# Attention of a hybrid decoder trunk: the products of probabilities and values wait for the pair of heads and alternate between the two halves of TensorE's columns

## The chip, the cores and the metric

The kernel runs on one NeuronCore of a Trainium2 chip. The metric is the device time of one execution in microseconds (us), lower is better.

## What is computed

A decoder trunk of two layers on 512 tokens of width 1024, all in 32-bit floats. Each layer has three token mixers with 6, 6 and 4 heads, then a feed-forward part (dense in the first layer, eight experts with the best two per token in the second) and a gated embedding. The change touches only the mixers. For each of the 16 heads of a layer it is causal attention:

```python
s = jnp.einsum('bhqd,bhkd->bhqk', qi, k) * scale          # 512 queries, 512 keys
s = jnp.where(k_pos[None, :] <= q_pos[:, None], s, -jnp.inf)
pr = jax.nn.softmax(s, axis=-1)
return jnp.einsum('bhqk,bhkd->bhqd', pr, v)               # v: 512 keys x 64
```

"Fox" heads (0 to 5) add a decay to the logits, "dilated" heads (0 to 5) add a mask with three windows, "latent" heads (0 to 3) take queries and keys of width 96 from small latent projections. Every head's values are 64 wide.

## The kernel before

There is no scheduler: each engine has its own program, written out in the order in which it runs, and waits on counters (semaphores) of the others. The functions called `attention` exist three times, for TensorE (PE, line 866), ScalarE (ACT, line 1438) and VectorE (DVE, line 1928), and walk through the same heads and the same plan.

For head h, TensorE does this, in order. `scores(h+1)` (L874) makes the logits of the next head, four blocks of queries with 128, 384, 256 and 512 keys. Then come steps of filler work: an entry of the plan says how many, first the lead, then one number after each block. A step is three products 128x128 by 512 (L822, L823, L824: a product in which both operands are split in a high and a low part). Eight steps are one unit of the projections that the next mixer needs, and each unit waits for its weights (ACT and POOL split them in two parts) and for a free bank. `turn_probs(h, kb)` (L886) transposes the probabilities of key block kb, 4, 3, 2 and 1 tiles of 128x128 for kb 0 to 3, into PSUM bank 4 (kb even) or 5 (kb odd). ScalarE's `even_block` (L1452) and VectorE's `odd_block` (L1961) copy these banks into the buffer `pt` in SBUF, which has room for one head. `values(h, kb)` (L899) multiplies the 64 columns of values with (4 - kb) x 128 columns of `pt` and adds up in bank 6: an even head writes partitions 0 to 63, an odd head 64 to 127. One such product is two instructions, two passes over the same columns, as are all the products with plain 32-bit operands.

So the places of `values` in a head are three: kb 0 between the fill after block 1 and `turn_probs(h, 2)`; kb 1 ahead of `turn_probs(h, 3)`; kb 2 and kb 3 together at the head's end. After kb 3 the counter `pv_done` goes up: the copies of the next head wait for it, since they overwrite `pt`, and after an odd head ScalarE takes bank 6 as `o_hi` (L1472) and VectorE the rest as `o_lo` (L1981).

VectorE's order in head h is `normalise(h)` (L1950, L1954), `maxima(h+1)` (L1938), the filler's work, block 1, more filler, block 3, filler, and after an odd head `o_lo`. ScalarE's is filler, block 0, filler, two of the exponentials of head h+1 (L1445), block 2, filler, the other two exponentials, filler. The dilated heads are filled with `latent_step`: its steps 27, 33 to 36 and 41 hold two small norms (a root on ScalarE, a reciprocal L1892 and products L1908, L1902 on VectorE, roundings L1436 on ScalarE), its steps 48 to 63 the latent projections, each with a rotation (L976) that VectorE finishes (L1920, L1922, L1925) and that the next product waits for. Steps 0 to 15 lie in dilated head 0, 16 to 26 in head 1, 27 to 37 in head 2, 38 to 48 in head 3, 49 to 58 in head 4, 59 to 65 in head 5.

Of the kernel before, what the change touches and what calls it, by code (L numbers as in the profile page):

```python
# [14 lines left out]
P = 128  # L15
D = 1024
T = 512
# [264 lines left out]
def build_trunk(nc, a, out):  # L282
    with ExitStack() as ctx:
# [29 lines left out]
        def at(name, shape, dt, offset):  # L313
            return nc.alloc_sbuf_tensor_at(name, shape, dt, offset=offset)


        h_hi, h_lo = at("h_hi", [P, KC, T], F32R, at_h), at("h_lo", [P, KC, T], F32R, at_h + 16384)
        pt = at("pt", [P, 10 * P], F32, at2)
        q_d = at("q_d", [P, 3, T], F32, at2 + 5120)
        k_d = at("k_d", [P, 3, T], F32, at2 + 11264)  # L320
        kept_at = (at0 + 61440, at0 + 63488, at0 + 59392) + tuple(at2 + 5120 + 2048 * n for n in range(6))
# [469 lines left out]
        def _(pe):  # L791
# [71 lines left out]
                    last = nc.tensor.transpose(ps[:, dst_bank, b * P:(b + 1) * P], src[:, b * P:(b + 1) * P], ident)  # L863
                return last

            def attention(q, k, v, heads, fill, plan, started=None):

                def scores(h):
                    for qb in QB_ORDER:
                        bank, c = SCORE_AT[qb]  # L870
                        n = (qb + 1) * P
                        if c == 0:
                            pe.wait_ge(s_taken, t.s_taken.now(back=2))
                        last = nc.tensor.matmul(ps[:, bank, c:c + n], q(h)[:, qb * P:(qb + 1) * P], k(h)[:, 0:n], start=True, stop=True)  # L874
                        if qb:
                            last.then_inc(s_done, t.s_done.inc())
                            t.s_taken.add()

                def turn_probs(h, kb):
                    taken = t.pt_odd if kb % 2 else t.pt_even  # L880
                    pe.wait_ge(taken.sem, taken.now())
                    for qb in QB_ORDER if kb == 0 else range(kb, TB):
                        if kb == 0:
                            pe.wait_ge(p_ready, t.p_ready.next())
                        at_col = prob_at(qb) + kb * P
                        last = nc.tensor.transpose(ps[:, 4 + kb % 2, (qb - kb) * P:(qb - kb + 1) * P],  # L886
                                                   probs[:, h % 2, at_col:at_col + P], ident)
                    last.then_inc(t_done, t.t_done.inc())
                    taken.add()

                def values(h, kb):
                    if kb == 0 and h == 0:
                        pe.wait_ge(v_ready, t.v_ready.now())
                    taken = t.pt_odd if kb % 2 else t.pt_even
                    pe.wait_ge(taken.sem, taken.now())
                    if kb == 0 and h % 2 == 0:
                        pe.wait_ge(olo_ready, t.olo_ready.now())
                    n, o = (TB - kb) * P, kb * TB * P - kb * (kb - 1) // 2 * P
                    last = nc.tensor.matmul(ps[h % 2 * HD:(h % 2 + 1) * HD, 6, kb * P:T], v(h, kb), pt[:, o:o + n],  # L899
                                            start=(kb == 0), stop=(kb == TB - 1), skip_group_check=True)  # L900
                    if kb == TB - 1:
                        last.then_inc(pv_done, t.pv_done.inc())

                scores(0)
                if started:
                    started()
                for h in range(heads):
                    lead, after0, after1, after2, after3 = plan[h]
                    if h + 1 < heads:
                        scores(h + 1)  # L910
                    fill(lead)
                    turn_probs(h, 0)
                    fill(after0)
                    turn_probs(h, 1)
                    fill(after1)
                    values(h, 0)
                    turn_probs(h, 2)
                    fill(after2)
                    values(h, 1)
                    turn_probs(h, 3)  # L920
                    fill(after3)
                    values(h, 2)
                    values(h, 3)
                    if h % 2:
                        t.olo_ready.add()

            def filler(step):

                at_step = [0]

                def fill(n):
                    for _ in range(n):
                        step(at_step[0])
                        at_step[0] += 1
                return fill
# [118 lines left out]
            for l in range(DEPTH):  # L1054
# [14 lines left out]
                for j in range(3):  # L1069
                    product(ps[:, (3, 7, 6)[j], :], next_unit(), block_cols(KC), h_hi, h_lo).then_inc(unit_done, t.unit_done.inc())  # L1070
                    if j:
# [3 lines left out]
                pe.wait_ge(negd_landed, 16 * (l + 1))  # L1075
                pe.wait_ge(qrow_ready, t.qrow_ready.next())
                attention(lambda h: q_all[0:HD + 1, h, :], lambda h: k_all[0:HD + 1, h, :],
                          lambda h, kb: v_all[:, kb, h * HD:(h + 1) * HD], FOX_HEADS, filler(dil_step), FOX_PLAN, lambda: fox_turned(2))

                pe.wait_ge(rope_ready, t.rope_ready.now())  # L1080
                attention(lambda h: q_d[h % 2 * HD:(h % 2 + 1) * HD, h // 2, :], lambda h: k_d[h % 2 * HD:(h % 2 + 1) * HD, h // 2, :],
                          lambda h, kb: v_d[:, kb, h * HD:(h + 1) * HD], DIL_HEADS, filler(latent_step), DIL_PLAN)

                t.k_ready.add(MLA_HEADS)
                pe.wait_ge(rope_ready, t.rope_ready.now())
                pe.wait_ge(k_ready, t.k_ready.now())
                attention(lambda h: q_m[0:QK_M, h, :], lambda h: k_m[0:QK_M, h, :],
                          lambda h, kb: v_m[:, kb, h * HD:(h + 1) * HD], MLA_HEADS, filler(kept_step), MLA_PLAN)
                pe.wait_ge(s_taken, t.s_taken.now())
                pe.wait_ge(gate_kept, t.gate_kept.now())  # L1090

# [277 lines left out]
        def _(act):  # L1369
# [68 lines left out]
            def attention(heads, chunk0, filled, plan):  # L1438
# [6 lines left out]
                        A(probs[part], probs[part], ACT.Exp, bias=sneg[:, s, qb:qb + 1],  # L1445
                          accum_out=ssum[:, s, qb:qb + 1]).then_inc(exp_done, t.exp_done.inc())

                def even_block(kb):
                    act.wait_ge(t_done, t.t_done.next())
                    act.wait_ge(pv_done, t.pv_done.now())  # L1450
                    n, o = (TB - kb) * P, kb * TB * P - kb * (kb - 1) // 2 * P
                    A(pt[:, o:o + n], ps[:, 4, 0:n], ACT.Copy).then_inc(pt_even, t.pt_even.inc())  # L1452
                    t.t_done.add()
                    if kb == TB - 2:
                        t.pv_done.add()

                exponentials(0, QB_ORDER)
                for h in range(heads):
                    lead, after0, after1, after2, after3 = plan[h]
                    filled(lead)  # L1460
                    even_block(0)
                    filled(after0 + after1)
                    if h + 1 < heads:
                        exponentials(h + 1, QB_ORDER[:2])
                    even_block(2)
                    filled(after2)
                    if h + 1 < heads:
                        exponentials(h + 1, QB_ORDER[2:])
# [367 lines left out]
        def _(dve):  # L1836
# [91 lines left out]
            def attention(heads, chunk0, kind, filled, plan, started=None):  # L1928
# [24 lines left out]
                        part = (slice(None), s, slice(prob_at(qb), prob_at(qb + 1)))  # L1953
                        V.tensor_scalar(probs[part], probs[part], srec[:, s, qb:qb + 1], None, ALU.mult).then_inc(p_ready, t.p_ready.inc())  # L1954

                def odd_block(kb):
                    t.t_done.add()
                    dve.wait_ge(t_done, t.t_done.next())
                    dve.wait_ge(pv_done, t.pv_done.now())
                    n, o = (TB - kb) * P, kb * TB * P - kb * (kb - 1) // 2 * P  # L1960
                    V.tensor_copy(pt[:, o:o + n], ps[:, 5, 0:n]).then_inc(pt_odd, t.pt_odd.inc())  # L1961
                    if kb == TB - 1:
                        t.pv_done.add()

                maxima(0)
# [2 lines left out]
                for h in range(heads):  # L1968
# [2 lines left out]
                    if h + 1 < heads:  # L1971
                        maxima(h + 1)
                    filled(lead + after0)
                    odd_block(1)
                    filled(after1 + after2)
                    odd_block(3)
                    filled(after3)
                    if h % 2:
                        dve.wait_ge(ohi_ready, t.ohi_ready.next())
# [438 lines left out]
```

## Time and profile before

| | us |
|---|---|
| median of three runs | 2311.54 |
| lowest, highest | 2311.09, 2311.95 |
| profiled execution | 2313.63 |
| its span, first to last instruction | 2311.8 |

The profile is of one execution. A row of a timeline has the start, the length and the engine; "x2" merges two instructions of one line that follow without a gap, and its shape is that of the first. Matmuls are pipelined and their ends are modelled, so that one is still "running" when the next has begun: what an instruction costs is the distance from its start to the start of the next. PE is TensorE's matmul, DVE VectorE, ACT ScalarE, POOL GpSimd. A bracket at the end of a row is the time that the engine was idle before it, and who ended it.

### The profile page before, as it was taken

To read this page: it belongs to the slowest core of one execution; us is meant where nothing else is said; L and a number is where in the kernel's file an instruction comes from. 1 tells how busy PE (TensorE), PEld (TensorE's weight loads), DVE (VectorE), ACT (ScalarE), POOL (GpSimd) and SP (SyncE) were. 2 spreads that over 40 slices of the span, in tenths; PEclk is the share of its full clock that TensorE was granted. 3 is DMA by queue.
4 is the path that set the end of the run, shared out by engine and by line. 5 is a ranking of instruction groups with operands and counts; after the bars stand their busy time and mean duration, and the time that the engine had idled before them with its cause. 6 is when DMAs were issued, how large, how long until landed. Compare 5 with 4: busy or idle time off the path is not lost.

```text
span 2311.8 us, 29933 instructions
## 1 busy us (share of the span) xinstructions
PE 2145.8 (93%) x10992; PEld 1754.6 (76%) x10993; DVE 786.7 (34%) x1526; ACT 714.7 (31%) x1144; POOL 549.2 (24%) x257
## 2 busy tenths in 40 slices
PE   5999899998999999879998999988999999999857
PEld 3766467876888887657664678768999999999845
DVE  6553631255220224573546312551101111111144
ACT  4433444333651332543334433331000000000034
POOL 1322123433443443223221234411000000000012
PEclk8999999999999999989999999988999999999979
DMA  4311112332332332213211133226899999989722
GB/s 106 83 46 48 42 42 71 97 91 82 91 105 86 93 108 90 64 48 82 55 44 37 46 82 95 87 92 178 235 262 250 247 239 245 264 234 246 201 75 72
DMA packets 513135, 275.03 MB, mean 119 GB/s; under 512 B 22294, under 2 KB 505110, under 8 KB 513058
## 3 DMA queue, kind: packets, MB, share of 16 engines
q1 hardware_dynamic: 508770, 259.30, 41.6%
q0 software_dynamic: 4288, 14.71, 2.0%
q8 instruction: 47, 0.77, 0.1%
q14 instruction: 30, 0.25, 0.0%
HBM read 264.51 MB, written 9.44 MB: 119 GB/s over the span
## 4 chain that ended last, share of the span: by engine, by line
PE 81%; DVE 7%; issue 5%; ACT 4%; DMA 1%; POOL 1%; DVEq 0%; ACTq 0%; POOLq 0%; SPq 0%
PE ps L1185 25%; PE ps L822 15%; PE ps L824 15%; PE ps L823 15%; PE ps L899 3%; PE ps L874 3%; PE ps L886 2%; DVE rstd L1892 1%; DVE tmp L2375 1%; POOL w_lo L720 1%; ACT w_hi L1409 1%; DVE tmp L1908 1%; DMA x_tok<-in_x_dram 1%; PE ps L963 0%; DVE h_lo L1902 0%
## 5 line engine op out<-in xcount | busy, mean ns | idle before, releaser
L720 POOL TENSOR_TENSOR w_lo<-w_raw,w_hi 128x1024 fp32r<-128x1024 f32 (+3 forms) x211 | 515.4, 2443 | 1130.8 <-ACT w_hi L1409 1130.8
L822 PE MATMUL ps<-h_hi,w_hi 128*128 128x512 f32 x1240 | 516.2, 416 | 68.7 <-DVE h_lo L1902 36.3
L824 PE MATMUL ps<-h_hi,w_lo 128*128 128x512 f32 x1240 | 491.9, 397 | 0.0
L823 PE MATMUL ps<-h_lo,w_hi 128*128 128x512 f32 x1240 | 491.7, 397 | 0.0
L1409 ACT ACTIVATE w_hi<-w_raw 128x1024 fp32r<-128x1024 f32 (+1 forms) x211 | 242.4, 1150 | 580.7 <-PE ps L824 580.6
L822 PEld LDWEIGHTS ps<-h_hi,w_hi 128*128 128x128 f32 x1240 | 239.6, 193 | 136.3 <-issue 67.0
L1185 PE MATMUL ps<-hg,ring_a 128*128 128x160 f32 x2048 | 287.4, 301 | 1.0 <-DVE hg L2299 1.0
L1185 PEld LDWEIGHTS ps<-hg,ring_a 128*128 128x128 f32 x2048 | 282.8, 191 | 1.2 <-issue 1.1
L824 PEld LDWEIGHTS ps<-h_hi,w_lo 128*128 128x128 f32 x1240 | 237.7, 192 | 52.0
L823 PEld LDWEIGHTS ps<-h_lo,w_hi 128*128 128x128 f32 x1240 | 238.8, 193 | 50.0 <-issue 5.7
L2281 DVE TENSOR_TENSOR ga<-silu,ps 128x160 f32<-128x160 f32 x88 | 28.2, 321 | 357.3 <-PE ps L1185 357.3
L767 POOL DMA_DIRECT2D y_rows<-rows_out x8 | 4.8, 598 | 580.6 <-DVE rest_out L2293 580.6
L1699 ACT ACTIVATE silu<-ps 128x160 f32<-128x160 f32 x88 | 26.8, 304 | 368.8 <-PE ps L1185 368.8
L1185 PE MATMUL ps<-hg,ring_b 128*128 128x160 f32 x768 | 108.2, 299 | 0.0
L1185 PEld LDWEIGHTS ps<-hg,ring_b 128*128 128x128 f32 x768 | 105.6, 190 | 0.0
L1185 PE MATMUL ps<-ga,ring_b 128*128 128x160 f32 x704 | 99.1, 300 | 0.5 <-DVE ga L2281 0.5
L1185 PE MATMUL ps<-ga,ring_a 128*128 128x160 f32 x704 | 96.9, 299 | 0.0
L1185 PEld LDWEIGHTS ps<-ga,ring_b 128*128 128x128 f32 x704 | 96.1, 190 | 1.1 <-DVE ga L2281 0.7
L1185 PEld LDWEIGHTS ps<-ga,ring_a 128*128 128x128 f32 x704 | 96.1, 190 | 0.0
L1961 DVE COPY pt<-ps 128x384 f32<-128x384 f32 x64 | 27.0, 422 | 170.3 <-PE ps L886 170.3
L886 PEld LDWEIGHTS ps<-const,probs 128*128 128x128 f32 x320 | 39.9, 143 | 58.8 <-issue 51.5
L1888 DVE TENSOR_TENSOR rstd<-rstd,sq 128x512 f32<-128x512 f32 x42 | 67.4, 1605 | 34.9 <-ACT sq L1415 34.8
(271 smaller groups left out, 2630.1 us busy)
## 6 DMA issues: line engine op xcount, KB each, us to landing
w_raw<-in_w_in_dram SPq DMA_DIRECT2D x92, 512.0 KB, 3.7
ring_a<-in_w_exp_gate_dram SPq DMA_DIRECT2D x64, 512.0 KB, 4.9
ring_a<-in_w_exp_up_dram SPq DMA_DIRECT2D x64, 512.0 KB, 4.8
ring_b<-in_w_exp_down_dram SPq DMA_DIRECT2D x32, 704.0 KB, 6.5
ring_a<-in_w_exp_down_dram SPq DMA_DIRECT2D x32, 704.0 KB, 7.9
ring_b<-in_w_exp_gate_dram SPq DMA_DIRECT2D x24, 512.0 KB, 5.7
ring_b<-in_w_exp_up_dram SPq DMA_DIRECT2D x24, 512.0 KB, 5.5
w_raw<-in_w_ffn_gate_dram SPq DMA_DIRECT2D x22, 512.0 KB, 3.8
```

The costliest lines, as they stand in the source:

```text
L720: nc.gpsimd.tensor_tensor(w_lo[:, s, 0:n * width], w_raw[:, s, 0:n * width], w_hi[:, s, 0:n * width].bitcast(F32), ALU.subtract).then_inc( ...
L822: nc.tensor.matmul(dst, wh, hi[:, k, :], start=(first and i == 0), stop=False)
L823: nc.tensor.matmul(dst, wh, lo[:, k, :], start=False, stop=False)
L824: matmul = nc.tensor.matmul(dst, wl, hi[:, k, :], start=False, stop=(last and i == n - 1))
L874: last = nc.tensor.matmul(ps[:, bank, c:c + n], q(h)[:, qb * P:(qb + 1) * P], k(h)[:, 0:n], start=True, stop=True)
L886: last = nc.tensor.transpose(ps[:, 4 + kb % 2, (qb - kb) * P:(qb - kb + 1) * P], probs[:, h % 2, at_col:at_col + P], ident)
L899: last = nc.tensor.matmul(ps[h % 2 * HD:(h % 2 + 1) * HD, 6, kb * P:T], v(h, kb), pt[:, o:o + n], start=(kb == 0), stop=(kb == TB - 1), sk ...
L1185: last = nc.tensor.matmul(ps[:, bank, 0:CAP], ring[slot][:, k * P:(k + 1) * P], acts[:, k, :], start=(k == 0), stop=(k == chunks - 1))
L1409: A(w_hi[:, s, 0:n], w_raw[:, s, 0:n], ACT.Copy).then_inc(hi_done, t.hi_done.inc())
L1888: V.tensor_tensor(rstd[:], rstd[:], sq[:, s, :], ALU.add).then_inc(sum_ready, t.sum_ready.inc())
L1961: V.tensor_copy(pt[:, o:o + n], ps[:, 5, 0:n]).then_inc(pt_odd, t.pt_odd.inc())
L2281: V.tensor_tensor(ga[:, f, :], silu[:, f % 2, :], ps[:, (2 * f + 1) % UNIT_BANKS, 0:CAP], ALU.mult)\
```

## The change

For an even head the two copying engines no longer write to `pt` but to a second place, `twin`. It lies in memory that is free at that time: for pair c the chunk c of `o_hi` and of `o_lo` (which that pair fills only at its end), and a third piece for block 2. TensorE leaves out `values` in the even head. In the odd head, at the same three places, it multiplies first the even head's block (PSUM partitions 0 to 63, the lower half of the columns of the array) and then the odd head's (64 to 127, the upper half). The copies of the odd head no longer wait for the even head's products; `pv_done` is counted once a pair. No DMA is added or moved. The arguments `chunk0` (0, 3, 6) number the pairs.

```diff
+        pt_cols = [sum(TB - b for b in range(kb)) * P for kb in range(TB)]
+        twin_rest = (at0 + 12288,) * 3 + (at0 + 8192, at2 + 5120, at2 + 5120) + (at1 + 10240,) * 2
+        twin = []
+        for c in range(KC):
+            wide = at(f"twin_a{c}", [P, T], F32, at0 + 2048 * c)
+            both = at(f"twin_b{c}", [P, T], F32, at0 + 16384 + 2048 * c)
+            rest = at(f"twin_c{c}", [P, 2 * P], F32, twin_rest[c])
+            twin.append((wide[:], both[:, 0:3 * P], rest[:], both[:, 3 * P:T]))
+
+        def pt_block(chunk, h, kb):
+            if h % 2 == 0:
+                return twin[chunk][kb]
+            return pt[:, pt_cols[kb]:pt_cols[kb] + (TB - kb) * P]
...
-                def values(h, kb):
-                    if kb == 0 and h == 0:
+                def values(pair, kb):
+                    if kb == 0 and pair == 0:
                         pe.wait_ge(v_ready, t.v_ready.now())
                     taken = t.pt_odd if kb % 2 else t.pt_even
                     pe.wait_ge(taken.sem, taken.now())
-                    if kb == 0 and h % 2 == 0:
+                    if kb == 0:
                         pe.wait_ge(olo_ready, t.olo_ready.now())
-                    n, o = (TB - kb) * P, kb * TB * P - kb * (kb - 1) // 2 * P
-                    last = nc.tensor.matmul(ps[h % 2 * HD:(h % 2 + 1) * HD, 6, kb * P:T], v(h, kb), pt[:, o:o + n],
-                                            start=(kb == 0), stop=(kb == TB - 1), skip_group_check=True)
+                    for h in (2 * pair, 2 * pair + 1):
+                        last = nc.tensor.matmul(ps[h % 2 * HD:(h % 2 + 1) * HD, 6, kb * P:T], v(h, kb), pt_block(chunk0 + pair, h, kb),
+                                                start=(kb == 0), stop=(kb == TB - 1), skip_group_check=True)
                     if kb == TB - 1:
                         last.then_inc(pv_done, t.pv_done.inc())
...
                     fill(after1)
-                    values(h, 0)
+                    if h % 2:
+                        values(h // 2, 0)
                     turn_probs(h, 2)
                     fill(after2)
-                    values(h, 1)
+                    if h % 2:
+                        values(h // 2, 1)
                     turn_probs(h, 3)
                     fill(after3)
-                    values(h, 2)
-                    values(h, 3)
                     if h % 2:
+                        values(h // 2, 2)
+                        values(h // 2, 3)
                         t.olo_ready.add()
...
-                def even_block(kb):
+                def even_block(h, kb):
                     act.wait_ge(t_done, t.t_done.next())
                     act.wait_ge(pv_done, t.pv_done.now())
-                    n, o = (TB - kb) * P, kb * TB * P - kb * (kb - 1) // 2 * P
-                    A(pt[:, o:o + n], ps[:, 4, 0:n], ACT.Copy).then_inc(pt_even, t.pt_even.inc())
+                    A(pt_block(chunk0 + h // 2, h, kb), ps[:, 4, 0:(TB - kb) * P], ACT.Copy).then_inc(pt_even, t.pt_even.inc())
                     t.t_done.add()
-                    if kb == TB - 2:
+                    if kb == TB - 2 and h % 2:
                         t.pv_done.add()
...
-                def odd_block(kb):
+                def odd_block(h, kb):
...
-                    n, o = (TB - kb) * P, kb * TB * P - kb * (kb - 1) // 2 * P
-                    V.tensor_copy(pt[:, o:o + n], ps[:, 5, 0:n]).then_inc(pt_odd, t.pt_odd.inc())
-                    if kb == TB - 1:
+                    V.tensor_copy(pt_block(chunk0 + h // 2, h, kb), ps[:, 5, 0:(TB - kb) * P]).then_inc(pt_odd, t.pt_odd.inc())
+                    if kb == TB - 1 and h % 2:
                         t.pv_done.add()
```

## Rows read from the trace of the kernel before

**Rows 1.** The page: the span, and busy time by engine.
```profile
span 2311.8 us, 29933 instructions
PE 2145.8 (93%) x10992; PEld 1754.6 (76%) x10993; DVE 786.7 (34%) x1526; ACT 714.7 (31%) x1144; POOL 549.2 (24%) x257
```

**Rows 2.** Busy time by stretch (fox, dilated, latent heads; first layer); then granted clock, DMA.
```profile
97.00:193.00 96.00, 95.36 (x406) 62.39 (x405) 49.03 (x145) 37.02 (x84) 23.36 (x10) 1.00 0.20 53
193.00:303.00 110.00, 97.68 (x374) 58.35 (x374) 55.92 (x153) 49.29 (x103) 18.08 (x9) 0.95 0.14 38
303.00:361.00 58.00, 58.00 (x252) 39.92 (x252) 18.47 (x82) 22.31 (x53) 13.74 (x7) 1.00 0.21 55
```

**Rows 3.** Timeline of TensorE in fox head 0 of the first layer.
```profile
109.40 0.39 PE L824 MATMUL ps<-h_hi,w_lo 128*128 128x512 f32 x1
109.63 0.60 PE L886 MATMUL ps<-const,probs 128*128 128x128 f32 x4
...
110.30 0.39 PE L823 MATMUL ps<-h_lo,w_hi 128*128 128x512 f32 x1
...
110.76 1.02 PE L963 MATMUL ps<-tmp,const 128*128 128x512 f32 x2
111.62 0.49 PE L886 MATMUL ps<-const,probs 128*128 128x128 f32 x3
...
113.10 0.40 PE L824 MATMUL ps<-h_hi,w_lo 128*128 128x512 f32 x1
113.43 1.07 PE L899 MATMUL ps<-pt,v_all 128*64 128x512 f32 x2
...
114.94 0.39 PE L823 MATMUL ps<-h_lo,w_hi 128*128 128x512 f32 x1
...
115.87 0.40 PE L824 MATMUL ps<-h_hi,w_lo 128*128 128x512 f32 x1
...
117.39 0.40 PE L823 MATMUL ps<-h_lo,w_hi 128*128 128x512 f32 x1
117.62 0.40 PE L824 MATMUL ps<-h_hi,w_lo 128*128 128x512 f32 x1
...
118.75 0.81 PE L874 MATMUL ps<-k_all,q_all 65*128 65x128 f32 x3
```

**Rows 4.** Groups by line and shape, 97 to 361 us: count, busy us, mean ns.
```profile
L963 PE MATMUL ps<-tmp,const 128*128 128x512 f32 x12 | 6.1, 592 | 0.0
```

**Rows 5.** Timeline of ScalarE and VectorE, dilated heads 2 and 3.
```profile
246.80 0.36 ACT L1452 ACTIVATE pt<-ps 128x256 f32<-128x256 f32 x1
247.18 1.28 ACT L1423 ACT_TABLE_LOAD   x1
...
250.98 0.71 ACT L1445 ACTIVATE probs<-probs,sneg 128x512 f32<-128x512 f32 x1
...
255.82 3.34 DVE L1892 RECIPROCAL rstd<-rstd 128x512 f32<-128x512 f32 x1
...
261.18 0.58 ACT L1452 ACTIVATE pt<-ps 128x512 f32<-128x512 f32 x1
```

**Rows 6.** Timeline of TensorE, dilated head 3: the first of its values.
```profile
261.81 1.97 PE L899 MATMUL ps<-pt,v_d 128*64 128x512 f32 x2 [3.43 <-ACT pt L1452]
```

**Rows 7.** The stretch that follows (columns as in rows 2).
```profile
261.80:263.70 1.90, 1.89 (x2) 0.29 (x2) 0.73 (x2) 0.94 (x4) 0.00 (x0) 0.50 0.02 4
```

**Rows 8.** Timeline of TensorE, dilated head 4.
```profile
285.18 0.47 PE L822 MATMUL ps<-ck_hi,w_hi 128*128 128x512 f32 x1 [3.41 <-DVE q_m L1925]
...
286.42 1.97 PE L899 MATMUL ps<-pt,v_d 128*64 128x512 f32 x2
...
292.10 0.50 PE L822 MATMUL ps<-ck_hi,w_hi 128*128 128x512 f32 x1 [0.45 <-DVE q_m L1925]
```

**Rows 9.** Timeline of TensorE at the end of fox head 5.
```profile
191.44 0.66 PE L863 MATMUL ps<-const,tmp 128*128 128x128 f32 x4 [0.64 <-ACT tmp L1498]
```

**Rows 10.** Timeline of VectorE: the probabilities of fox head 5 are made ready.
```profile
180.39 1.27 DVE L1954 TENSOR_SCALAR probs<-probs,srec 128x128 f32<-128x128 f32 x4
```

**Rows 11.** Timeline of TensorE: the first transpose of fox head 5.
```profile
183.55 0.27 PE L886 MATMUL ps<-const,probs 128*128 128x128 f32 x1
```

More of the change, by code:

```diff
@@ L864, in turn, with attention @@
                 return last
-            def attention(q, k, v, heads, fill, plan, started=None):
+            def attention(q, k, v, heads, chunk0, fill, plan, started=None):
                 def scores(h):
@@ L1077, in _ @@
                 attention(lambda h: q_all[0:HD + 1, h, :], lambda h: k_all[0:HD + 1, h, :],
-                          lambda h, kb: v_all[:, kb, h * HD:(h + 1) * HD], FOX_HEADS, filler(dil_step), FOX_PLAN, lambda: fox_turned(2))
+                          lambda h, kb: v_all[:, kb, h * HD:(h + 1) * HD], FOX_HEADS, 0, filler(dil_step), FOX_PLAN, lambda: fox_turned(2))
                 pe.wait_ge(rope_ready, t.rope_ready.now())
                 attention(lambda h: q_d[h % 2 * HD:(h % 2 + 1) * HD, h // 2, :], lambda h: k_d[h % 2 * HD:(h % 2 + 1) * HD, h // 2, :],
-                          lambda h, kb: v_d[:, kb, h * HD:(h + 1) * HD], DIL_HEADS, filler(latent_step), DIL_PLAN)
+                          lambda h, kb: v_d[:, kb, h * HD:(h + 1) * HD], DIL_HEADS, 3, filler(latent_step), DIL_PLAN)
                 t.k_ready.add(MLA_HEADS)
@@ L1087, in _ @@
                 attention(lambda h: q_m[0:QK_M, h, :], lambda h: k_m[0:QK_M, h, :],
-                          lambda h, kb: v_m[:, kb, h * HD:(h + 1) * HD], MLA_HEADS, filler(kept_step), MLA_PLAN)
+                          lambda h, kb: v_m[:, kb, h * HD:(h + 1) * HD], MLA_HEADS, 6, filler(kept_step), MLA_PLAN)
                 pe.wait_ge(s_taken, t.s_taken.now())
@@ L1460, in attention @@
                     filled(lead)
-                    even_block(0)
+                    even_block(h, 0)
                     filled(after0 + after1)
@@ L1464, in attention @@
                         exponentials(h + 1, QB_ORDER[:2])
-                    even_block(2)
+                    even_block(h, 2)
                     filled(after2)
@@ L1973, in attention @@
                     filled(lead + after0)
-                    odd_block(1)
+                    odd_block(h, 1)
                     filled(after1 + after2)
-                    odd_block(3)
+                    odd_block(h, 3)
                     filled(after3)
```

## The prediction

> **What bounds the kernel now.** I read the page first: TensorE is busy 93% of the span, no other engine more than 34% [rows 1]. That is an average, so the second view is busy time by stretch over the three groups of heads. In the fox heads TensorE is busy 95.4 of 96 us and in the latent heads all of 58; in the dilated heads it stands still for 12.3 of 110 us, while VectorE is at about half everywhere [rows 2]. The second layer has the same stretches. So in 10 of the 16 heads of a layer an instruction less on TensorE is time won, and in the six dilated ones it has to be asked, wait by wait, who ends it. What follows behind the heads is dense products again and shifts as a whole.
>
> **What a head's values cost now.** The timeline of TensorE in one head shows it from start to start [rows 3]. Ahead of any values, L824 at 109.40, four transposes and one L822 lead to L823 at 110.30: 0.90 us. A transpose is 0.11 (four last 0.60, three 0.49). With values in between and two transposes it is 113.10 to 114.94, 1.84 us, where 0.90 - 2 x 0.11 = 0.68 would be due: kb 0 costs 1.16. With one transpose it is 115.87 to 117.39, 1.52 against 0.57: kb 1 costs 0.95. At the head's end 117.62 to 118.75 is 1.13 against 0.23, the distance of one product (109.40 to 109.63): kb 2 and 3 cost 0.90. Together 3.01 us a head.
>
> Of that the passes are this much: a plain 32-bit product of 512 columns lasts 1.02 for its two passes and 0.592 for one [rows 3, 4], so a pass takes 0.43. A head has 512 + 384 + 256 + 128 = 1280 columns, two passes: 2 x 1280/512 x 0.43 = 2.15. The other 3.01 - 2.15 = 0.86 us is entry and exit at three places: the first pass comes 0.33 after L824 in place of 0.23, and its own distance to the second is 1.07 - 0.59 = 0.48 in place of 0.43 [rows 3, 4].
>
> **What the change takes off in a pair.** Three places of six go, 0.86 us, where TensorE is the bound. The added work at the three that stay is the even head's passes, 2.15, and five changes of column half: one each for kb 0 and kb 1, three for kb 2 and 3.
>
> The trace has no product that runs beside one of the other half, so I bound it. One end: the passes stay one after another, nothing is won. The other: a pass of one half starts together with the last pass of the other. Instructions start in order, low, low, high, high, so at each change only one pass lies beside another: 0.43 at kb 0, 0.32 at kb 1, and at kb 2 and 3, where four products stand in a row, 0.21 twice; 1.17 in all. The start of weights costs 0.05 (0.48 - 0.43) at some four of them, which leaves 0.98. I take this end, for these reasons. A value product uses 64 of 128 columns and writes other partitions of the bank than its neighbour. And the columns can be read fast enough: the split products take 512 columns of 32 bits each 0.23 us, a plain pass takes the same bytes in 0.43 [rows 3], so two plain passes at once ask for about what is delivered already. A regular pair thus gives 0.86 + 0.98 = 1.84 us, or 0.86 without overlap. Six pairs of a layer are regular (three fox, the first dilated, two latent): 12 x 1.84 = 22.1 us.
>
> The Trainium skill bears on both halves of this (TensorEngine Tiling (Array Packing), Key Properties): changing the tiling mode drains TensorE, and different tiles of a mode can load weights and multiply in parallel. The trace agrees on the first, with 0.10 and 0.05 at the entry; no row here shows the second.
>
> **The second dilated pair (heads 2 and 3) gives nothing.** Its odd head waits 3.43 us for ScalarE's copy of block 0 [rows 6]. Followed back, this is a chain without TensorE [rows 5]: block 2 of head 2 copied at 246.80 without a pause, then a table load, a root, another load and the exponentials to 251.7, on VectorE the probabilities and maxima, the reciprocal of 3.34 at 255.82, then the norm's products, and the copy at 261.18, which stands behind the roundings in ScalarE's order. Head 2's values run beside that chain. Taking them away makes TensorE arrive 3 us earlier and wait some 6.4 us; the chain ends when it did. But they are now done after the wait: + 2.15 - 0.98 = + 1.17 us a layer, - 2.3 us of gain for both (- 4.3 without overlap). The clock is granted at 0.50 (1.2 GHz) behind the wait [rows 7] and will be so again, after a longer idle time; I take the loss as unchanged.
>
> **The third dilated pair (heads 4 and 5).** Head 4's kb 0 follows a wait of 3.41 and runs at the low clock, 286.42 to 288.31 [rows 8]. Without it the next steps fall in that stretch and take double, so the rotation L976 comes only some 1.1 us sooner instead of 1.9, and with it the wait at 292.10. kb 1 (0.95) lies between the rotation and that wait and is swallowed: the wait grows from 0.45 to 1.4. kb 2 and 3 (0.90) are behind it and count. So head 4 gives 2.0, head 5 takes 1.17: + 0.8 a layer, 1.7 for both (- 0.3 without overlap).
>
> **The end of fox head 5.** TensorE waits 0.64 for ScalarE [rows 9]; kb 1 stands ahead of it and grows by 0.38 (0.64 without overlap), which fits in the wait. I counted that growth at full price above, so 0.8 comes back (1.3).
>
> **What costs nothing.** The copies are as many and as long as before and go to another address; their waits on `pv_done` become weaker. In an even head `turn_probs(h, 2)` now meets the wait for block 0's copy where `values` met it, two steps behind: the copy had been long there. Behind a shorter even head the probabilities of the next must be ready sooner. The tightest place is fox head 5: they end at 181.66, the first transpose is at 183.55 [rows 10, 11]; kb 2 and 3 of head 4 are gone from in front of it, VectorE's last block too comes earlier, and 1.9 - 0.9 = 1 us at least is left. If that cover went, the price would be what is missing, up to 0.9 us a pair. The stall at the start of the dilated heads hangs on their first scores and moves with them.
>
> **Sum.** 22.1 - 2.3 + 1.7 + 0.8 = 22.3 us less than the profiled span of 2311.8. The span agrees with the median, 2311.54, to 0.3 us; 1.8 us of the profiled execution lie outside its span, and the sum leaves them alone. On the median: 2311.5 - 22.3 = 2289.2, so 2289.
>
> **Rivals.**
> (a) The halves do not overlap, so that the alternation in the title does nothing, and only the merging of places pays: 12 x 0.86 - 4.3 - 0.3 + 1.3 = 7.0 us, 2304.5. For it: no row shows an overlap, and in kb 2 and 3 products follow at full distance. Against it: the half-used columns and the reading rate above.
> (b) The halves do not overlap and each change costs c, since the array must at least partly empty. 16 pairs x 5 changes = 80 c. The gain of 7.0 is gone at c = 0.09; over 0.2% (4.6 us) is lost from c = 0.145. The nearest price is that of an entry from the split products, 0.10 + 0.05 = 0.15: 7.0 - 12 = - 5.0, 2316.5. If the pipeline empties fully, it is what a pass lasts beyond its distance, 0.592 - 0.43 = 0.16, and the 0.05: 0.21, 16.8 us, 2321.3. Against it: entries change the shape of the array and these do not. It decides at the five changes inside the odd head.
> (c) The changes hide all but the weight load, c = 0.05: 7.0 - 4.0 = 3.0 us, 2308.5, within 0.2%. The Trainium skill has a rule that would do this (TensorE: Matmul & The Clock Gate, The mechanism): weights load under a running product only if the row groups differ, and here both halves use all rows; no row here shows a load for the other half.
>
> **Chances.** The forecast 0.55, partial overlap included; (a) 0.24; (c) and milder cases of (b) 0.10; (b) beyond 0.145 0.08; a gain beyond the forecast 0.03, above all if with head 2 shorter POOL's splitting gets out of the way of VectorE's chain. Faster by over 0.2%: 0.82; within 0.2% (about what a measurement of this kernel can tell from no change): 0.10; slower: 0.08. The range goes from full overlap of 1.17 a pair (16 x 0.19 = 3 us more, and 2 for a shorter chain: 2284) to just beyond (a): 2306.
>
> **What would show it.** In a fox odd head the high half's first pass should start about 0.05 after the low half's second, not 0.43; kb 0 should span three passes, about 1.3 us, not 1.7. Even heads should show no L899, and no new idle time at L886. The wait at dilated head 3 should be 6 to 6.5 us, that at 292.10 about 1.4, the one at the end of fox head 5 near 0.2. The prediction is wrong if the starts stay 0.43 apart (a), if they are wider (b), or if the chain behind the long wait moves.

## The result, and the profile after

| | before | changed |
|---|---|---|
| median | 2311.32 us (4 runs) | 2276.82 us (4 runs) |
| lowest, highest | 2309.80, 2311.95 | 2275.02, 2280.49 |
| ratio, 95% interval | | 0.9849 [0.9837, 0.9862] |
| span of the profiled execution | 2311.8 | 2276.3 |

The change takes 34.5 us off, 1.5%. The forecast was 22.3 us (2289, range 2284 to 2306): the right direction, but too small, and the time lies below the range.

The page of the changed kernel, against [rows 1]:

```profile
span 2276.3 us, 29933 instructions
PE 2102.6 (92%) x10992; PEld 1746.0 (77%) x10993; DVE 786.9 (35%) x1526; ACT 714.4 (31%) x1144; POOL 550.2 (24%) x257
```

The work is the same in number, and TensorE is "busy" 43 us less. Busy time by stretch for the three groups of heads, against [rows 2]:

```profile
97.00:185.00 88.00, 87.36 (x406) 61.81 (x406) 48.22 (x144) 36.96 (x83) 22.36 (x11) 1.00 0.22 60
185.00:290.00 105.00, 88.67 (x360) 56.48 (x358) 56.45 (x152) 46.87 (x99) 18.24 (x8) 0.91 0.15 39
```

In the fox heads TensorE is as full as before. In the dilated heads it now stands still 16.3 us, 4 more than before, and the granted clock is 0.91 in place of 0.95. The timeline of TensorE in fox head 1, the first with products of a pair (L913 is what L899 was, L836 to L838 the split products, L900 the transposes, L888 the scores), against [rows 3]:

```profile
127.96 0.40 PE L838 MATMUL ps<-h_hi,w_lo 128*128 128x512 f32 x1
128.28 0.64 PE L913 MATMUL ps<-twin_a,v_all 128*64 128x512 f32 x1
128.29 0.64 PE L913 MATMUL ps<-pt,v_all 128*64 128x512 f32 x1
128.76 0.59 PE L913 MATMUL ps<-twin_a,v_all 128*64 128x512 f32 x1
128.77 0.59 PE L913 MATMUL ps<-pt,v_all 128*64 128x512 f32 x1
129.29 0.44 PE L900 MATMUL ps<-const,probs 128*128 128x128 f32 x2
...
133.68 0.43 PE L913 MATMUL ps<-twin_c,v_all 128*64 128x256 f32 x1
133.69 0.43 PE L913 MATMUL ps<-pt,v_all 128*64 128x256 f32 x1
133.95 0.38 PE L913 MATMUL ps<-twin_c,v_all 128*64 128x256 f32 x1
133.95 0.38 PE L913 MATMUL ps<-pt,v_all 128*64 128x256 f32 x1
```

`twin` is the even head's block (low half), `pt` the odd head's (high half). The high half's first pass starts 0.01 us after the low half's first, not after its second. Both then go on in step, pass by pass. From L838 to the transposes it is 1.33 us, exactly what one head alone took (113.10 to 114.43 in the kernel before). So the odd head pays for two heads what it paid for one.

Where the time goes can be read pair by pair, from the start of the pair's first transpose to that of the next pair's (the last latent pair is cut off at its second head), in us:

| pair | layer 1: before, changed, gain | layer 2: before, changed, gain |
|---|---|---|
| fox 1 | 31.86, 28.82, 3.04 | 31.87, 28.82, 3.05 |
| fox 2 | 31.18, 28.14, 3.04 | 31.18, 28.14, 3.04 |
| fox 3 | 35.92, 32.12, 3.80 | 35.21, 32.16, 3.06 |
| dilated 1 | 30.92, 27.13, 3.79 | 30.03, 27.15, 2.88 |
| dilated 2 | 37.79, 39.45, - 1.65 | 37.83, 39.36, - 1.53 |
| dilated 3 | 39.76, 41.13, - 1.37 | 39.81, 37.44, 2.37 |
| latent 1 | 31.30, 28.21, 3.09 | 31.30, 28.21, 3.09 |
| latent 2 | 11.80, 8.67, 3.13 | 11.80, 8.67, 3.13 |

The gains add up to 35.96; the spans differ by 35.5. That the two are so near is in part chance: outside the heads the profiles differ as well. The first head's first transpose starts at 109.63 before and only at 112.03 in the changed kernel, which had 6.8 us of low clock ahead of it (from 51.6) where the kernel before had none at that place, another 2.3 us are lost between the two layers, and some 4.3 us are won behind the second layer's heads. A regular pair gains 3.04 to 3.13, the first dilated one of layer 2 only 2.88. The two entries near 3.8 hold one stretch of low clock, 3.4 us from 207.0, that the profile of before had there and this one not.

In the second dilated pair the long wait has moved and split, seen in the waits of TensorE from 185 to 290 us (total, times, longest):

```profile
PE ps L836 <- DVE q_m L1940: 7.3, 4, 3.4
PE ps L913 <- ACT pt L1467: 5.0, 1, 5.0
...
PE ps L900 <- DVE probs L1969: 1.2, 1, 1.2
PE ps L900 <- DVE twin_b L1975: 0.7, 1, 0.7
```

Before it was one wait of 3.43 [rows 6]; now 5.0 + 1.2 + 0.7 = 6.9. Most of that is TensorE arriving 3 us sooner. But the chain of the other engines has grown too: head 2's first transpose starts 11.27 us earlier than in the kernel before (228.24 and 239.51), head 3's first values only 10.36 us (251.45 and 261.81), so 0.9 us are lost in between. Timelines of ScalarE, VectorE and POOL at that place show why, first in the kernel before:

```profile
252.90 1.06 ACT L1409 ACTIVATE w_hi<-w_raw 128x1024 fp32r<-128x1024 f32 x1 [1.11 <-PE ps L824]
254.03 1.85 POOL L720 TENSOR_TENSOR w_lo<-w_raw,w_hi 128x768 fp32r<-128x768 f32 x1 [11.41 <-ACT w_hi L1409]
255.02 0.89 DVE L1945 TENSOR_SCALAR sneg<-smax 128x4 f32<-128x4 f32 x1
```

Then in the changed kernel:

```profile
240.43 1.05 ACT L1425 ACTIVATE w_hi<-w_raw 128x1024 fp32r<-128x1024 f32 x1
...
240.77 2.89 DVE L1969 TENSOR_SCALAR probs<-probs,srec 128x128 f32<-128x128 f32 x4
...
245.37 0.17 DVE L1960 TENSOR_SCALAR sneg<-smax 128x4 f32<-128x4 f32 x1
245.45 3.35 DVE L1907 RECIPROCAL rstd<-rstd 128x512 f32<-128x512 f32 x1
```

```profile
241.55 1.82 POOL L734 TENSOR_TENSOR w_lo<-w_raw,w_hi 128x768 fp32r<-128x768 f32 x1 [10.20 <-ACT w_hi L1425]
```

The four multiplications of `normalise` take 2.89, in layer 2 as well, where they take 1.27 in most heads [rows 10] and at most 1.71 in any other; they end just after POOL's splitting of the weights does (243.37). Before, ScalarE's half of that split waited for TensorE's unit (1.11 us, released by L824); now the unit is done in time and ScalarE does not wait, so POOL's half comes sooner and falls on `normalise` instead of on the maxima. The price was not nothing before either: the small product behind the maxima (`sneg`) took 0.89 us under POOL's work and takes 0.17 now. So the chain pays 2.89 - 1.27 = 1.62 more and 0.72 less, which are the 0.9 us.

The low clock behind the waits is the other loss. Two stretches, columns as in [rows 2]:

```profile
249.60:256.40 6.80, 4.95 (x13) 1.74 (x13) 2.47 (x4) 4.06 (x9) 0.00 (x0) 0.50 0.00 1
276.90:290.50 13.60, 11.80 (x34) 7.78 (x32) 3.79 (x10) 5.26 (x12) 0.00 (x0) 0.50 0.09 27
```

The clock was granted at half for 6.8 and for 13.6 us, where the kernel before had 3.4 behind each of its waits. The second stretch is what the third dilated pair of layer 1 lost; in layer 2, where the heads do the same work, it was 3.4 long and the pair gained 2.37.

### The profile page after: what moved, and what is told of

It is laid out like the page before. It is cut to its first block, busy times and chain, and to the rows that moved or that the text cites. A ratio compares the mean times of both kernels' runs of the same rounds, so it can differ in the third digit from the quotient of the medians.

```text
span 2276.3 us, 29933 instructions
## 1 busy us (share of the span) xinstructions
PE 2102.6 (92%) x10992; PEld 1746.0 (77%) x10993; DVE 786.9 (35%) x1526; ACT 714.4 (31%) x1144; POOL 550.2 (24%) x257
## 4 chain that ended last, share of the span: by engine, by line
PE 80%; DVE 7%; issue 6%; ACT 4%; DMA 1%; POOL 1%; DVEq 0%; ACTq 0%; POOLq 0%; SPq 0%
PE ps L1201 25%; PE ps L836 15%; PE ps L838 15%; PE ps L837 15%; PE ps L888 3%; PE ps L913 2%; PE ps L900 2%; DVE rstd L1907 1%; DVE tmp L2389 1%; POOL w_lo L734 1%; ACT w_hi L1425 1%; DVE tmp L1923 1%; DMA x_tok<-in_x_dram 1%; PE ps L979 0%; PE ps L877 0%
## 5 line engine op out<-in xcount | busy, mean ns | idle before, releaser
L836 PE MATMUL ps<-h_hi,w_hi 128*128 128x512 f32 x1240 | 517.9, 418 | 67.1 <-DVE h_lo L1917 35.5
L838 PE MATMUL ps<-h_hi,w_lo 128*128 128x512 f32 x1240 | 493.4, 398 | 0.0
L836 PEld LDWEIGHTS ps<-h_hi,w_hi 128*128 128x128 f32 x1240 | 239.9, 193 | 136.1 <-issue 65.7
L838 PEld LDWEIGHTS ps<-h_hi,w_lo 128*128 128x128 f32 x1240 | 238.8, 193 | 52.4
L2300 DVE COPY y_t<-ps 128x160 f32<-128x160 f32 x64 | 20.8, 325 | 171.4 <-PE ps L1201 171.4
L2214 DVE TENSOR_TENSOR tmp<-sg,ps 128x512 f32<-128x512 f32 x30 | 18.8, 683 | 169.1 <-PE ps L838 169.1
```

Source lines behind the costliest of these rows:

```text
L836: nc.tensor.matmul(dst, wh, hi[:, k, :], start=(first and i == 0), stop=False)
L838: matmul = nc.tensor.matmul(dst, wl, hi[:, k, :], start=False, stop=(last and i == n - 1))
```

## Experiments

The runs form three groups, each on one chip beside the kernel before (9 runs each). Both heads in one half, the order at the pair's end, head 2's values in their place and the later split ran beside a median of 2313.6 us; the changed kernel again, the last two together, the later norm and the later norm with the later split beside 2312.8; the last kernel, and the later norm with the later split once more, beside 2313.7. One and the same kernel had medians of 2267.32 and 2264.19 on two chips, so differences of a few us between medians are weak evidence; the lengths of the pairs in the traces carry more.

**Both heads in one half.**

```diff
-                        last = nc.tensor.matmul(ps[h % 2 * HD:(h % 2 + 1) * HD, 6, kb * P:T], v(h, kb), ...
+                        last = nc.tensor.matmul(ps[0:HD, 6, kb * P:T], v(h, kb), ...
```

> The changed kernel, but both heads of a pair write the same half (partitions 0 to 63), so nothing can run beside it; the output of the attention is not the reference's, the odd head's products are added to the even head's. Theory A (the two halves run side by side through both passes, and this is where the gain beyond the forecast comes from): in the odd head the starts of the value passes are 0.43 apart again, four passes in a row at the first block; each of the 16 pairs costs 2.15 us more, less 0.6 a layer that fits into the wait at the end of fox head 5: 2277 + 33 = about 2310, the time of the kernel before within a few us. Theory B (the gain is mostly the three places that are left out, with their entries and exits, and what moved around them): about 2285 to 2295.

The whole took 2960.72 us, which says nothing on the question: with other attention outputs the experts' routing changes, and TensorE does 8448 products of the experts in place of the 4224 of after (1182.9 us busy in place of 590.4). I had not thought of that. The heads lie ahead of it and can be read. The timeline of fox head 1:

```profile
125.33 0.40 PE L838 MATMUL ps<-h_hi,w_lo 128*128 128x512 f32 x1
125.66 1.07 PE L913 MATMUL ps<-twin_a,v_all 128*64 128x512 f32 x2
126.57 1.02 PE L913 MATMUL ps<-pt,v_all 128*64 128x512 f32 x2
127.52 0.44 PE L900 MATMUL ps<-const,probs 128*128 128x128 f32 x2
```

Four passes in a row, 2.19 us from L838 to the transposes instead of 1.33. The first fox pair takes 30.95 us, 2.13 more than in the changed kernel (28.82) and 0.91 less than before (31.86); the second pair costs 2.13 as well. So merging the places is worth 0.91 of the 3.04, and the overlap 2.13, all of a head's passes (2.15). Theory A holds in place and size in the heads; its forecast for the whole time was not tested. Both heads in one half also means that they write the same partitions of the bank, so the run does not separate the columns of the array from the partitions behind them.

**The order low, low, high, high at the pair's end.**

```diff
+                    if kb == TB - 1:
+                        return
+                    if kb == TB - 2:
+                        pe.wait_ge(t.pt_odd.sem, t.pt_odd.now())
                     for h in (2 * pair, 2 * pair + 1):
...
+                        for b in (kb,) if kb < TB - 2 else (TB - 2, TB - 1):
...
```

> The changed kernel, but at the pair's end the order is low block 2, low block 3, high block 2, high block 3, in place of low, high, low, high. If TensorE starts products strictly in the order of the program and a product of the other half can only join the one that is running, the two low ones last 0.64, and high block 2 joins only low block 3: 1.07 in place of 0.64, 0.43 us more in each of 16 pairs, about 2283.5. If it reaches past a waiting product to one of the other half, nothing changes: 2277.

2277.11 us (ratio to before 0.9835 [0.9817, 0.9852]), no change that can be seen. A fox pair takes 28.94 us, 0.12 more than in the changed kernel (28.82) and not 0.43 more. The timeline:

```profile
130.54 0.40 PE L918 MATMUL ps<-twin_c,v_all 128*64 128x256 f32 x1
130.55 0.43 PE L918 MATMUL ps<-pt,v_all 128*64 128x256 f32 x1
130.78 0.38 PE L918 MATMUL ps<-twin_c,v_all 128*64 128x256 f32 x1
130.82 0.38 PE L918 MATMUL ps<-pt,v_all 128*64 128x256 f32 x1
130.99 0.27 PE L918 MATMUL ps<-twin_b,v_all 128*64 128x128 f32 x1
```

In the program `twin_b` (low, block 3) stands ahead of the 256 columns of `pt` (high, block 2); on the chip the latter starts first, 0.01 us after `twin_c`. Here a product that must wait for its own half does not hold up the next one of the other half.

**The changed kernel again, beside the later norm and the two pairs of changes.**

> The changed kernel itself, once more, beside the following ones on the same chip. Its time should be 2275 to 2280. Theory (the stretches of low clock behind the two waits in the dilated heads, 6.8 and 13.7 us in the first layer where the kernel before had 3.4 and 3.4, belong to this kernel, since its waits are longer and TensorE does less between them): the same lengths again, at least 6.8 behind the longer wait. Rival (they are chance): 3.4 each in some execution, and the time some 4 us shorter there.

2277.57 us (2275.35 to 2282.69), ratio 0.9850 [0.9835, 0.9866]. The stretches of low clock had the same four lengths, 6.8 and 13.7 us in layer 1, 6.8 and 3.4 in layer 2. Both profiles of this kernel and that of the previous experiment have them, so they are not chance from one execution to the next; three profiles do not show that every execution has them.

**Head 2's values back in their place (second dilated pair only).**

```diff
-                    if h % 2:
-                        values(h // 2, 0)
+                    own = (h,) if chunk0 + h // 2 == 4 else None
+                    if h % 2 or own:
+                        values(h // 2, 0, own)
...
```

and the same for the other blocks, where `own` is the list of heads that `values` takes.

> The changed kernel, but in the second dilated pair head 2 does its own values in its own place, as in the kernel before. They lie ahead of the long wait. Theory A: they are free in either place (in the odd head they run beside its own), so only the side effects show. If the 0.9 us a layer by which the chain behind the long wait grew come from POOL's splitting having moved onto VectorE's normalising, this moves it back and saves some 0.9 a layer, and the shorter wait (3.4 in place of 5.0) some of the low clock behind it: 2277 - 2 to 3 = 2274 to 2275. If the chain grew for another reason: 2277 or slightly more.

2272.19 us (2269.34 to 2274.96), ratio 0.9815 [0.9799, 0.9831]: 5 us below the previous experiment's kernel on the same chip (2277.11), more than expected, though the two intervals overlap. The long wait is 3.4 again, POOL's splitting falls on the maxima, and the stretches of low clock in layer 1 are 3.4 and 3.4. But in layer 2 both are 6.8:

```profile
248.10:251.50 3.40, 3.28 (x7) 1.44 (x7) 0.84 (x2) 1.43 (x6) 0.00 (x0) 0.52 0.01 2
272.00:275.40 3.40, 3.40 (x10) 2.18 (x9) 0.32 (x1) 1.17 (x3) 0.00 (x0) 0.51 0.59 154
1203.90:1210.70 6.80, 5.72 (x11) 2.18 (x12) 1.80 (x3) 4.12 (x10) 0.60 (x1) 0.50 0.00 0
```

So the shorter wait did not bring the shorter stretch everywhere. Counted in pairs, the second dilated one gained 1.6 us in layer 1 and 0.5 in layer 2; the third gained 3.4 in layer 1, where its low clock fell from 13.6 to 3.4 us, and lost 1.0 in layer 2, where it rose from 3.4 to 6.8.

**ScalarE's split of weights behind the maxima.**

```diff
                 if i == 39:
+                    act.wait_ge(neg_ready, t.neg_ready.now() + 1)
                     keep(0, 3)
```

> The changed kernel, but ScalarE's split of the weights at step 39 of the dilated heads waits until VectorE has the maxima of head 4, so that POOL's part of it runs beside the reciprocal instead of the normalising of head 3. Theory (POOL's split stops VectorE's tensor_scalar from SBUF, which lasted 2.09 in place of 0.48 us): the last tensor_scalar of head 3 is 0.48 again, the long wait at head 3 ends 1.5 us sooner in each layer if the reciprocal is not stopped by POOL: 2274. Rival: the reciprocal or what follows it is stopped in its place: 2277.

2269.95 us (2267.91 to 2271.13), ratio 0.9808 [0.9793, 0.9822]. VectorE, then POOL, then TensorE behind the long wait:

```profile
237.81 1.27 DVE L1970 TENSOR_SCALAR probs<-probs,srec 128x128 f32<-128x128 f32 x4
...
240.88 3.35 DVE L1908 RECIPROCAL rstd<-rstd 128x512 f32<-128x512 f32 x1
```

```profile
242.14 1.80 POOL L734 TENSOR_TENSOR w_lo<-w_raw,w_hi 128x768 fp32r<-128x768 f32 x1 [13.74 <-ACT w_hi L1425]
```

```profile
246.88 1.11 PE L913 MATMUL ps<-twin_a,v_d 128*64 128x512 f32 x1 [4.74 <-ACT pt L1467]
```

`normalise` is 1.27 again, and the reciprocal lasts 3.35 with POOL's work under it as without. The second dilated pair is 2.5 and 2.35 us shorter than in the changed kernel, more than the 1.5 of the chain: all four low stretches are now 3.4. The third pair of layer 1 is 3.4 us shorter for the same reason. The wait itself is still 4.74 us, as TensorE no longer waits for head 3's probabilities and arrives sooner, and the low clock behind it is 3.4 us all the same.

**Head 2's values in their place and the later split together.**

> Head 2's values in their own place and ScalarE's split at step 39 behind the maxima of head 4, both. Theory (both earlier experiments took the same 0.9 to 1.5 us out of the same chain, the other part of their gain being shorter low clock): the gains do not add, 2268 to 2270, as with the later split alone. Rival (they are separate): about 2265.

2269.21 us (2267.90 to 2273.59), ratio 0.9813 [0.9799, 0.9827]. As expected, they do not add: the second dilated pair takes 37.08 and 36.94 us, with the later split alone 36.97 and 37.01. But the low clock in the third pair of layer 1 is as long as in the changed kernel again, though the wait ahead of head 3's values is down to 2.7 us and the low clock behind it is 3.4:

```profile
272.10:285.80 13.70, 11.90 (x34) 7.88 (x32) 3.79 (x10) 5.36 (x12) 0.00 (x0) 0.50 0.09 26
```

That pair takes 41.13 us, the length that it has in the changed kernel. So neither of the two changes rids it of that stretch as a rule.

**The small norm behind the copies.**

```diff
-                if i == 41:
+                if i == 47:
                     norm_hi(range(2), ck_hi)
-                if i == 47:
                     act.wait_ge(rope_ready, t.rope_ready.next())
...
-                if i == 41:
+                if i == 47:
                     t.unit_done.add(2 + KEPT_EARLY), t.sq_ready.add(2)
```

> The changed kernel, but the second small norm of the dilated heads (reciprocal, products, roundings) is moved on VectorE and ScalarE from step 41 to step 47, behind the copies of head 3's blocks 0, 1 and 2 and ahead of block 3. Theory (the wait at head 3's first values is only the copy of block 0 standing behind this norm): that wait of 5 us goes; a smaller one comes at the pair's last products, which wait for block 3, by VectorE's 6 us of norm against some 5 us of TensorE's work, and the following waits on the rotations stay. The pair ends some 3 to 4 us sooner in each layer, and less low clock: 2277 - 7 = 2270. Rival (VectorE is full from there to the rotations, so its work only changes places): within 2 us of 2277.

2270.85 us (2269.79 to 2272.82), ratio 0.9817 [0.9804, 0.9831]. The wait of 5.0 is gone, and one of 1.54 stands where expected:

```profile
245.77 0.64 PE L913 MATMUL ps<-twin_a,v_d 128*64 128x512 f32 x1
...
251.81 0.32 PE L913 MATMUL ps<-twin_b,v_d 128*64 128x128 f32 x1 [1.54 <-DVE pt L1974]
```

The pair gained 2.3 and 2.2 us, less than the 3 to 4 expected: behind the wait there is still a low clock of 6.8 us in both layers.

**The later norm and the later split.**

> The previous kernel and in it also ScalarE's split at step 39 behind the maxima of head 4. Theory (POOL's split holds VectorE's normalising up by 1.6 us, and VectorE's work is what ends this stretch even with the norm moved): 2 to 3 us below the previous one, about 2267. Rival (with the norm moved VectorE has slack there): the same as the previous one.

2267.32 us (2266.49 to 2273.36), ratio 0.9808 [0.9792, 0.9824]. The median is what the theory had, but the interval overlaps that of the later norm alone; the pairs say more. The second dilated one is shorter by 2.8 us in layer 1 (34.36 and 37.17) and 2.9 in layer 2 (34.21 and 37.15), more than expected; the third of layer 1 is 2.2 longer (39.89 and 37.70), with 10.2 us of low clock where the later norm alone had 3.4. On the next chip, beside the last kernel, its median was some 3 us below what was expected: 2264.19 (2258.44 to 2267.18), ratio 0.9777 [0.9762, 0.9792].

> The kernel with the later norm and the later split at step 39 once more, on the same chip as the previous run: 2267 to 2268.

**And the other split of weights that meets VectorE.** At step 55 of the dilated heads VectorE's addition of a rotation took 2.50 us in this kernel, with POOL's splitting from 266.99 to 269.33:

```profile
267.38 2.50 DVE L1940 TENSOR_TENSOR q_m<-tmp 96x512 f32<-96x512 f32 x1
```

```diff
                     if hd < MLA_HEADS - 1:
                         act.wait_ge(head_done, t.head_done.next())
                     else:
-                        split_hi()
                         act.wait_ge(unit_done, t.unit_done.next())
...
+                    if hd == MLA_HEADS - 1:
+                        act.wait_ge(rope_ready, t.rope_ready.now() + 1)
+                        split_hi()
```

> The kernel with the later norm and the later split at step 39, and in it the other split of the weights that meets VectorE (at step 55, dilated head 4) is moved on ScalarE behind its copy and behind the third rotation of the queries. Theory (POOL's split stops VectorE's instructions that read two or one operand from SBUF, as at step 39): the addition of the third rotation lasts 0.69 us in place of 2.50, the wait of 3.41 us at the first latent key product becomes about 1.6, and the low clock behind it shortens or goes: 1.8 to 3.5 us a layer, 2267 - 5 = 2262. Rival (the addition is slow for another reason, or the split only stops the next rotation): 2267.

2257.49 us (2255.81 to 2260.09), ratio 0.9761 [0.9748, 0.9774]. The addition, then the granted clock (the 1.00 behind the busy times) over all dilated heads of layer 1:

```profile
264.06 0.69 DVE L1942 TENSOR_TENSOR q_m<-tmp 96x512 f32<-96x512 f32 x1
```

```profile
183.00:283.00 100.00, 89.46 (x400) 57.06 (x401) 56.66 (x168) 49.72 (x104) 20.26 (x9) 1.00 0.16 46
```

No low clock is left in the dilated heads of layer 1, one stretch of 3.4 us in those of layer 2. The wait at the first latent key product is 1.59 us, as forecast (about 1.6), and the longest one there is 2.2. This is the version with the lowest median: 6.7 us below its neighbour on the chip, and 19 below the changed kernel. The 6.7 us are uncertain: the two intervals overlap, and two of the neighbour's five executions took 2258.44 and 2259.44 us, with a mean granted clock of 0.971 over the whole span where the profiled one had 0.965. That profiled execution was the slowest of the five, so its low clock makes the gain look larger in the traces (11.3 us between the spans).

## Why the prediction was wrong

**Merging the places: right.** Put at 0.86 us a pair, measured 0.91 (both heads in one half against the kernel before).

**The overlap: the step that failed, by its size.** I took 0.98 us a pair and called 1.17 the upper bound: "Instructions start in order, low, low, high, high, so at each change only one pass lies beside another". That was no bound. I had read the two passes of a product in the trace as two entries of a queue. They are one product in the program, and the trace of the changed kernel shows the high half's first pass beside the low half's first. The order experiment adds that TensorE even starts a later product of the other half before an earlier one of the same half. So all of the head's passes are hidden, 2.13 us a pair. For 12 regular pairs that is 12 x 1.15 = 13.8 us above the forecast, more than the whole miss of 12.2. The reasons for taking the upper end (half the columns, and a reading rate that is enough for two) pointed the right way, and spoke as much for a bound of 2.15: then the range would have reached 2311.5 - 22.3 - 16 x 1.17, about 2270, and held the result. The trace of before alone could not tell which. A gain beyond the forecast had been given a chance of 0.03.

Term by term, in the two profiles: the regular pairs gave 38.1 us where the sum has 22.1 (13.8 of the difference is overlap, 0.6 the merging, some 1.6 low clock that the profile of before had there); the second dilated pairs - 3.2 for - 2.3; the third ones + 1.0 for + 1.7; the end of fox head 5 nothing for + 0.8.

The rule that I had weighed there (the Trainium skill, TensorEngine Tiling (Array Packing), Key Properties) says that different tiles of a mode load weights and multiply in parallel; the trace agrees, with starts 0.01 us apart.

**The second dilated pair: the right place, another price.** It gives nothing, as said, and even loses 1.65 and 1.53 us a layer where I had 1.17. But not by the moved work, which is free behind the wait as elsewhere. The chain without TensorE is not fixed: POOL's split, which TensorE's progress starts, moved onto it (the later split took 1.6 us off it: from head 2's first transpose to head 3's first values it is 21.59 us there, 23.21 in the changed kernel and 22.30 before), and the low clock behind the wait lasts 6.8 us instead of 3.4. The other failed steps are "the chain ends when it did" and "I take the loss as unchanged". That the low clock is longer because the wait is longer is not shown: with the later split a wait of 4.74 us had 3.4 us behind it, and with head 2's values in their place one of 3.4 had 6.8 in layer 2. What I had named as a possible extra gain, POOL out of the way of that chain, came with the other sign. The wait was forecast at 6 to 6.5 us; it is 5.0, with 1.2 and 0.7 ahead of it.

**The third dilated pair: right in mechanism, upset by the clock.** The wait ahead of the first latent key products stayed 3.41, the one behind the rotation grew to 1.29 (1.4 expected). Put at + 0.8 us, which full overlap in head 5 makes 2.0, it gave 2.37 in layer 2, where the low clock stayed at 3.4 us, and - 1.37 in layer 1, where it lasted 13.6.

**The end of fox head 5: void.** The wait is 0.64 as before, since kb 1 did not grow; the 0.8 us returned never left.

**What was to cost nothing: mostly so.** No L900 waits in fox or latent heads. Two waits that I did not list, 0.7 for block 1's copy and 1.2 for head 3's probabilities, stand in the second dilated pair and are parts of the long one.

**Rivals.** (a) is refuted by the timeline, and the experiment in one half shows what it would have been: a pair gains 0.91. With (b) and (c) the starts would have been further apart than 0.43; they are 0.01 apart. The rule beside (c) (the Trainium skill, TensorE: Matmul & The Clock Gate, The mechanism: weights load under a running product only if the row groups differ) does not hold for these products: both halves use all rows, and the high one's weights load 0.01 us behind the low one's (PEld is the loading of weights):

```profile
128.28 0.13 PEld L913 LDWEIGHTS ps<-twin_a,v_all 128*64 128x64 f32 x1 [0.36 <-issue]
128.29 0.13 PEld L913 LDWEIGHTS ps<-pt,v_all 128*64 128x64 f32 x1
```

## What to carry to other kernels

In this kernel two products that use different halves of TensorE's columns and follow each other directly cost what one costs, whole passes (1.33 us from L838 to the transposes for one head and for two); look for narrow products that can be held back until their partner is ready. A bound that rests on an assumed order of issue is an assumption: keep the hard bound (all of the smaller one hidden) in the range. When the bounding engine gets faster, everything that its progress starts moves too, here the splitting of weights on POOL onto VectorE's chain, so list what it triggers around each long wait, and order such work behind the chain by a wait of its own.

## What I had not expected of the hardware

POOL's subtraction of two operands in SBUF stops some of VectorE's instructions, not all. Stopped: multiplications by a per-row value with SBUF on both sides (2.89 for four instead of 1.27) and an addition of two SBUF operands (2.50 instead of 0.69). Not stopped: the maxima, which read PSUM, and the reciprocal (3.35 with and without). The small product behind the maxima, from and to SBUF, took 0.89 with POOL at work and 0.17 without. The Trainium skill (SBUF — State Buffer, Who interferes with whom) says this as a rule: VectorE and GpSimd share one pair of ports by an exclusive lock, taken by VectorE's two-port modes and by its instructions with two SBUF inputs, and whoever comes second waits for the whole instruction. The trace agrees, with the numbers above; both collisions, undone, made the pairs that held them shorter.

The clock behind a wait in the dilated heads stayed at 1.2 GHz for 3.4, 6.8, 10.2 or 13.7 us in different runs of these kernels, while TensorE worked (busy 4.95 of 6.8 us and 11.80 of 13.6 us in the changed kernel). The longest followed a wait of 3.4 us, not the wait of 5.0. Both profiles of the changed kernel show the same lengths in these heads, but its two layers, whose heads do the same work, do not (13.7 and 3.4 us behind the same wait). What decides the length is open.
